# Lambda vectors loaded first, both one-hot look-ups of a head at once, and its selection in sixteen pieces between the dots

**Profile.** How to read it: one execution, slowest core, us unless ns; L and a number is a source line. 1 busy time by engine, 2 the same in 40 slices (tenths; PEclk the granted TensorE clock), 3 DMA queues, 4 the chain that set the end, 5 groups by cost and what they waited for, 6 DMA issues and landing times.

```text
span 1987.4 us, 24191 instructions
## 1 busy us (share of the span) xinstructions
PE 1680.9 (85%) x8090; PEld 871.3 (44%) x8090; DVE 1408.4 (71%) x3119; ACT 816.3 (41%) x2304; POOL 938.9 (47%) x825
## 2 busy tenths in 40 slices
PE   8996866776777888998889999789899978999776
PEld 5862326555544333463334445334444433345331
DVE  2778734655676878767877786887778687785766
ACT  0121223434223555444455544454555444443442
POOL 3888625666403444444434444444443444434541
PEclk9998977889878899999899999889999999988988
DMA  7553221222156999999999999999999999998996
GB/s 259 163 190 122 70 85 54 82 67 76 44 216 270 402 421 419 406 405 405 410 420 400 396 405 414 417 410 399 381 422 418 396 421 410 421 396 314 422 401 264
DMA packets 103337, 620.76 MB, mean 312 GB/s; under 512 B 12100, under 2 KB 15556, under 8 KB 36272
## 3 DMA queue, kind: packets, MB, share of 16 engines
q0 software_dynamic: 85792, 580.97, 73.3%
q1 hardware_dynamic: 17424, 38.27, 5.4%
HBM read 613.53 MB, written 5.59 MB: 312 GB/s over the span
## 4 chain that ended last, share of the span: by engine, by line
PE 31%; DMA 18%; DVE 15%; ACT 3%; issue 3%; POOL 0%; POOLq 0%; ACTq 0%; DVEq 0%
PE ps L1744 22%; DMA p_ring<-in_peer_uv_dram,p_idx 17%; DVE p_ring L1981 6%; PE ps L1691 4%; PE ps L1667 2%; PE ps L1637 1%; ACT p_dg L1860 1%; DVE share L1900 1%; DMA p_ring<-in_peer_uv_dram,p_idr 1%; ACT L1854 1%; ACT p_wgt L1856 1%; PE ps L1639 1%; DVE share L1885 1%; DVE p_junk L1889 1%; DVE share L1904 1%
## 5 line engine op out<-in xcount | busy, mean ns | idle before, releaser
L1744 PE MATMUL ps<-p_ring,p_dg 128*128 128x512 f32 x2048 | 984.1, 634 | 152.5 <-ACT p_dg L1860 145.2
L1577 POOL DMA_INDIRECT p_ring<-in_peer_uv_dram,p_idx x512 | 594.1, 1160 | 811.7 <-PE ps L1744 699.6
L1981 DVE CUSTOM_DVE_ANT_0 p_ring<-p_ring,share 128x1024 f32<-128x1024 f32 x512 | 616.4, 1225 | 288.0 <-DMA p_ring<-in_peer_uv_dram,p_idx 283.2
L1744 PEld LDWEIGHTS ps<-p_ring,p_dg 128*128 128x128 f32 x2048 | 400.8, 202 | 698.6 <-issue 443.4
L1854 ACT ACTIVATE p_gel<-p_dot 128x1 f32<-128x1 f32 x512 | 103.2, 202 | 592.3 <-DVE p_dot L1981 591.2
L1860 ACT ACTIVATE p_dg<-table_long,p_wgt 128x128 f32<-128x128 f32 x512 | 205.7, 402 | 16.7
L1856 ACT ACTIVATE p_wgt<-p_gel,p_gate 128x1 f32<-128x1 f32 x512 | 150.8, 295 | 16.6
L274 PE MATMUL ps<-xT,w_ring 128*128 128x268 f32 x448 | 103.5, 394 | 9.4 <-DMA xT<-in_xT_dram 6.8
L299 PE MATMUL ps<-w_ring,xT 128*128 128x512 f32 (+1 forms) x224 | 104.3, 622 | 5.4 <-ACT kv L401 5.4
L1142 POOL TENSOR_TENSOR w_out<-w_out,share 128x512 f32<-128x512 f32 x56 | 71.7, 1280 | 64.0 <-ACT share L1039 62.9
L274 PEld LDWEIGHTS ps<-xT,w_ring 128*128 128x128 f32 x448 | 86.2, 193 | 26.8 <-issue 6.7
(11 more groups left out here) (401 smaller groups left out, 1913.5 us busy)
## 6 DMA issues: line engine op xcount, KB each, us to landing
w_ring<-in_w_in_dram SPq DMA_DIRECT2D x5, 2048.0 KB, 10.0
p_ring<-in_peer_uv_dram,p_idx POOLq DMA_INDIRECT x512, 10.1
w_out<-in_w_out_dram SPq DMA_DIRECT2D x2, 2048.0 KB, 10.7
wq<-in_pk_wq_dram SPq DMA_DIRECT2D x1, 4096.0 KB, 13.9
xT<-in_xT_dram SPq DMA_DIRECT2D x4, 536.0 KB, 6.6
kv<-in_w_in_dram SPq DMA_DIRECT2D x1, 2048.0 KB, 12.4
w_out<-q_rows POOLq DMA_DIRECT2D x8, 256.0 KB, 3.5
share<-in_x_tok_dram SPq DMA_DIRECT2D x4, 512.0 KB
```

The source lines that it names most:

```text
L1577: pool.indirect_dma_start(out=dst, out_offset=None, in_=io[table], in_offset=bass.IndirectOffsetOnAxis(ap=at, axis=0)).then_inc(s_to, 16)
L1744: mm = pe.matmul(acc[:, a, :], dg[:, j % DG, :], Vr[:, j % R, a * 512:(a + 1) * 512], start=(at == 0), stop=(at == SLOTS - 1), skip_group_ ...
L1981: dve.tensor_tensor_reduce(Ur[:, r, :], Ur[:, r, :], x, 1.0, 0.0, ALU.mult, ALU.add, dot[:, j % RC:j % RC + 1]).then_inc(s_dot, 1)
```

**Old kernel.**

- median of 3 runs: 1989.55 us
- lowest, highest: 1984.99, 1993.37 us
- the profiled execution, its own time: 1989.54 us
- its span: 1987.4 us
- TensorE busy: 1680.9 us (85%)
- VectorE busy: 1408.4 us (71%)
- ScalarE busy: 816.3 us (41%)
- GpSimd busy: 938.9 us (47%)
- read and written in HBM: 613.53 MB, 5.59 MB
- chain of waits, share of the span: TensorE 31%, DMA 18%, VectorE 15%, ScalarE 3%

**Task.**

```python
lam = (jnp.exp(jnp.sum(lam_q1 * lam_k1)) - jnp.exp(jnp.sum(lam_q2 * lam_k2)) + lam_init)

q = (xt @ wq).reshape(blk, 8, 2, 64)
s = jnp.einsum('thcd,hckd->thck', q, subkeys)           # 8 heads, 2 x 128 keys
s1, i1 = lax.top_k(s[:, :, 0], 16)
s2, i2 = lax.top_k(s[:, :, 1], 16)
cand_s = s1[..., :, None] + s2[..., None, :]            # 256 candidates
cand_i = i1[..., :, None] * 128 + i2[..., None, :]
top_s, sel = lax.top_k(cand_s, 16)
idx = take_along_axis(cand_i, sel)                      # 128 experts for each token
gate = softmax(top_s)
act = gelu(einsum('thed,td->the', U[idx], xt))
out = einsum('the,thed->td', gate * act, V[idx])        # rows of 1024
```

**Modification.** In the second stage the lambda vectors are loaded first, on a semaphore of their own; the wait for all four loads, which stood ahead of the product `qkd`, is replaced by a wait for the lambda vectors ahead of their own use, and one for the other three loads ahead of the second tile. In the retrieval the two one-hot look-ups of a head (256 elements for each token, compare, multiply, sum) become one of 512 elements, and each of the four pieces of the selection is cut in quarters. For heads 2 to 7 (3 to 7 in the first tile) a quarter follows each dot of a group; other heads run their four quarters one after the other.

```diff
--- before.py
+++ after.py
@@ -634,7 +634,7 @@
         s_proj, s_gc = sem("proj"), sem("gc")
         s_first_pe, s_first_act, s_first_dve = sem("first_pe"), sem("first_act"), sem("first_dve")
         s_wout, s_wq, s_wf, s_vm = [sem(f"wout{i}") for i in range(2)], sem("wq"), sem("wf"), sem("vm")
-        s_ld, s_st = sem("ld"), sem("st")
+        s_ld, s_lam, s_st = sem("ld"), sem("lam"), sem("st")
         s_tr, s_trc = sem("tr"), sem("trc")
         s_A, s_Am = sem("A"), sem("Am")
         s_A0, s_X = sem("A0"), sem("X")
@@ -674,10 +674,10 @@
 
         @block.sync
         def _(sp):
+            sp.dma_start(lam4[:, :, :], io["lams"].partition_broadcast(P)).then_inc(s_lam, 16)
+            sp.dma_start(S0[:, :, :, :], io["state"]).then_inc(s_ld, 16)
             sp.dma_start(lnw[:, :], io["lnx_w"].partition_broadcast(P)).then_inc(s_ld, 16)
             sp.dma_start(lnb[:, :], io["lnx_b"].partition_broadcast(P)).then_inc(s_ld, 16)
-            sp.dma_start(S0[:, :, :, :], io["state"]).then_inc(s_ld, 16)
-            sp.dma_start(lam4[:, :, :], io["lams"].partition_broadcast(P)).then_inc(s_ld, 16)
             sp.wait_ge(s_so, 1)
             sp.dma_start(m.vtok[0:NMETA, NT, :], m.vmeta[:, :]).then_inc(s_vm, 16)
             sp.wait_ge(s_Y, NT + 1)
@@ -1289,10 +1289,10 @@
             own = c("one8")[0:NB].unsqueeze(2)
             link(dve.tensor_tensor(qk, m.qks[0:NB, 0, :], m.qks[0:NB, 1, :], ALU.mult))
             link(dve.tensor_reduce(qks[:, :], qk.rearrange("p (x d) -> p x d", d=DH), AX.X, ALU.add))
-            dve.wait_ge(s_ld, 64)
             link(dve.tensor_tensor(qkd, qks[:, :].unsqueeze(1).broadcast_to([NB, NB, 8]), own.broadcast_to([NB, NB, 8]), ALU.mult), s_nk)
             link(dve.memset(picked, 0.0))
             link(dve.memset(picked[:, NB - 1:NB], 1.0))
+            dve.wait_ge(s_lam, 16)
             for a in range(2):
                 link(dve.tensor_tensor(lamj, lam4[:, 2 * a, :], lam4[:, 2 * a + 1, :], ALU.mult))
                 link(dve.tensor_reduce(lam2[:, a:a + 1], lamj, AX.X, ALU.add))
@@ -1318,6 +1318,8 @@
                 link(dve.tensor_reduce(attB.rearrange("p g b h -> p (g b h)"), ps[:, 2, :].rearrange("p (x y) -> p x y", y=2), AX.X, ALU.add), s_att)
 
             for ti in range(NTL):
+                if ti == 1:
+                    dve.wait_ge(s_ld, 48)
                 prepare(ti)
                 chain(ti)
                 if ti:
@@ -1441,12 +1443,12 @@
         qT = junk[:, :].rearrange("p (k t) -> p k t", k=KT)
         st = m.st
         s = sb("s", [P, 2 * PKH, NKEY])
-        work = sb("work", [P, 256])
+        work = sb("work", [P, 512])
         vals = sb("vals", [P, 2, TOPK])
         ix = sb("ix", [P, 2, TOPK], U32)
         ixf = sb("ixf", [P, 2, TOPK])
         cand = sb("cand", [P, TOPK, TOPK])
-        eq = work[:, :].rearrange("p (a b) -> p a b", a=TOPK)
+        eq = work[:, :].rearrange("p (x a b) -> p x a b", x=2, a=TOPK)
         tv = sb("tv", [P, 2, TOPK])
         sel = sb("sel", [P, TOPK], U32)
         sab = sb("sab", [P, 2, TOPK], U32)
@@ -1904,14 +1906,18 @@
                     last = dve.tensor_tensor(x[:, cs], x[:, cs], ps[0:n, a, :], ALU.add)
                 link(last, s_to)
 
-            def top16(val, ind, src, n):
+            def top16(val, ind, src, n, quarter):
 
                 w = work[0:n, 0:src.shape[1]]
-                link(dve.max(val[:, 0:8], src))
-                dve.max_index(ind[:, 0:8], val[:, 0:8], src)
-                link(dve.match_replace(w, val[:, 0:8], src, -3.0e38))
-                link(dve.max(val[:, 8:16], w))
-                return dve.max_index(ind[:, 8:16], val[:, 8:16], w)
+                if quarter == 0:
+                    link(dve.max(val[:, 0:8], src))
+                if quarter == 1:
+                    dve.max_index(ind[:, 0:8], val[:, 0:8], src)
+                    link(dve.match_replace(w, val[:, 0:8], src, -3.0e38))
+                if quarter == 2:
+                    link(dve.max(val[:, 8:16], w))
+                if quarter == 3:
+                    link(dve.max_index(ind[:, 8:16], val[:, 8:16], w))
 
             def gates(t, h):
                 n = rows_at(t)
@@ -1922,38 +1928,50 @@
                                        ALU.mult), s_gate)
 
             def head(t, h, piece):
+                if beside_dots(t, h):
+                    return
+                for quarter in range(G):
+                    head_part(t, h, piece, quarter)
+
+            beside_dots = lambda t, h: t < NT and h >= (2 if t else 3)
+
+            def head_part(t, h, piece, quarter):
                 n = rows_at(t)
-                if piece == 0:
+                if piece == 0 and quarter == 0:
                     if h and (t or h > 1):
                         gates(t, h - 1)
                     elif h == 0 and t:
                         gates(t - 1, PKH - 1)
                 if t == NT and h == 1:
                     return
-                if piece == 0:
+                if piece == 0 and quarter == 0:
                     if t == 0 and h == 0:
                         dve.wait_ge(s_h0_act, 2)
                     elif h == (t == 0) or (h == 4 and t < NT):
                         dve.wait_ge(s_scc, 4 * t + (h // 2 + 2 if t < NT else 1))
                 if piece < 2:
                     x = piece
-                    link(top16(vals[0:n, x, :], ix[0:n, x, :], s[0:n, x * PKH + h if t < NT else x, :], n))
-                if piece == 1:
+                    top16(vals[0:n, x, :], ix[0:n, x, :], s[0:n, x * PKH + h if t < NT else x, :], n, quarter)
+                if piece == 1 and quarter == 3:
                     link(dve.tensor_copy(ixf[0:n], ix[0:n]))
                     link(dve.tensor_tensor(cand[0:n], vals[0:n, 0, :].unsqueeze(2).broadcast_to([n, TOPK, TOPK]),
                                            vals[0:n, 1, :].unsqueeze(1).broadcast_to([n, TOPK, TOPK]), ALU.add))
                 if piece == 2:
-                    link(top16(tv[0:n, h % 2, :], sel[0:n, :], cand[0:n].rearrange("p a b -> p (a b)"), n))
+                    top16(tv[0:n, h % 2, :], sel[0:n, :], cand[0:n].rearrange("p a b -> p (a b)"), n, quarter)
+                if piece == 2 and quarter == 3:
                     link(dve.tensor_scalar(nmax[0:n, h % 2:h % 2 + 1], tv[0:n, h % 2, 0:1], -1.0, None, ALU.mult), s_tv)
+                if piece == 3 and quarter == 0:
                     dve.tensor_scalar(sab[0:n, 0, :], sel[0:n, :], 4, None, ALU.logical_shift_right)
                     link(dve.tensor_scalar(sab[0:n, 1, :], sel[0:n, :], 15, None, ALU.bitwise_and))
                     link(dve.tensor_copy(sabf[0:n], sab[0:n]))
-                if piece == 3:
-                    for x in range(2):
-                        link(dve.tensor_tensor(eq[0:n], sabf[0:n, x, :].unsqueeze(2).broadcast_to([n, TOPK, TOPK]),
-                                               c("iota16")[0:n].unsqueeze(1).broadcast_to([n, TOPK, TOPK]), ALU.is_equal))
-                        link(dve.tensor_tensor(eq[0:n], eq[0:n], ixf[0:n, x, :].unsqueeze(1).broadcast_to([n, TOPK, TOPK]), ALU.mult))
-                        link(dve.tensor_reduce(ia[0:n, x, :], eq[0:n], AX.X, ALU.add))
+                if piece == 3 and quarter == 0:
+                    link(dve.tensor_tensor(eq[0:n], sabf[0:n].unsqueeze(3).broadcast_to([n, 2, TOPK, TOPK]),
+                                           c("iota16")[0:n].unsqueeze(1).unsqueeze(1).broadcast_to([n, 2, TOPK, TOPK]), ALU.is_equal))
+                if piece == 3 and quarter == 1:
+                    link(dve.tensor_tensor(eq[0:n], eq[0:n], ixf[0:n].unsqueeze(2).broadcast_to([n, 2, TOPK, TOPK]), ALU.mult))
+                if piece == 3 and quarter == 2:
+                    link(dve.tensor_reduce(ia[0:n], eq[0:n], AX.X, ALU.add))
+                if piece == 3 and quarter == 3:
                     link(dve.scalar_tensor_tensor(idx[0:n, t % 2, TOPK * h:TOPK * (h + 1)], ia[0:n, 0, :], float(NKEY), ia[0:n, 1, :],
                                                   ALU.mult, ALU.add), s_idx)
                     if t == 0 and h == 0:
@@ -1972,7 +1990,7 @@
                         dve.memset(qz, 0.0)
                     scale(0, t + 1, x, n, s_x1)
 
-            def dots(g, x):
+            def dots(g, x, t=None):
                 if G * g >= RC:
                     dve.wait_ge(s_gel, G * g - RC + G)
                 for j in range(G * g, G * g + G):
@@ -1980,9 +1998,14 @@
                     dve.wait_ge(s_row[r], 16 * (j // R + 1))
                     dve.tensor_tensor_reduce(Ur[:, r, :], Ur[:, r, :], x, 1.0, 0.0, ALU.mult, ALU.add,
                                              dot[:, j % RC:j % RC + 1]).then_inc(s_dot, 1)
+                    if t is not None:
+                        here = g - GR * t
+                        h, piece = 2 + here // 4, here % 4
+                        if h < PKH and (t or here >= 4):
+                            head_part(t, h, piece, j % G)
 
             def gather(t, part, grp):
```

(2 more changed lines are left out.)

**After the run.** Run time went down by 1.2%.

| | before | after |
|---|---|---|
| median of 3 runs | 1989.55 us | 1961.5 us |
| lowest, highest | 1984.99, 1993.37 us | 1957.59, 1973.02 us |
| ratio | | 0.9884, 95% interval 0.9838 to 0.9929 |
| span of the profiled execution | 1987.4 us | 1959.5 us |
| TensorE busy | 1680.9 us | 1661.8 us |

The kernel became 28 us faster in the medians, and the two spans differ by 27.9 us. Of these 2.5 us were there at the first gather (0.5 us of them gone again by the first dot); 25.9 us came from the first dot to the last: 12.5 us in the slots 0 to 448, 11.5 us in the sixteen slots from 448 on, 1.9 us behind them. A slot is one gather of 128 rows with its dot and its matmuls. TensorE, with the same 8090 matmuls, was busy for 19.1 us less.

The account below looks back on a forecast made before the run. Transfers were taken to set the retrieval's pace, with TensorE full where the next tile is projected. From 1989.55 us, 4.5 us for the second stage's start and 7 us for bursts gave 1978 us, range 1967 to 1990 us.

Parts of the forecast that it names:

- The wait for four loads goes: Start of second stage: VectorE's 9.41 us wait and TensorE's 4.96 us idle go, nearly all carried to first gather, minus 4.5 us.
- Shorter bursts, a sixth of the 47 us of lost rate: Retrieval, 14th to 38th slice: quarters make weights come more evenly and free the ring earlier, gaining 7 us.
- The slice of the span with only 314 GB/s: Retrieval: one of the places where TensorE is full projecting the next tile; most lost rate is not VectorE's.
- The work that one joined look-up saves: Retrieval: three operations replace six, saving some 0.5 us for each of 33 heads, nearly all turned into waiting.
- The strongest way to be slower: Retrieval: quarters delay second to fourth dots where TensorE is the bound, 12 us, giving 1997 us; slower by over 0.5%: 0.06.

**Why the time fell by 28 us and not by 11.5.**

The prediction's sum was 4.5 us for the wait at the start of the second stage and 7 us for shorter bursts of VectorE in the retrieval, 1978 us with a range of 1967 to 1990 us. The time was 1961.5 us. Both gains are there; the second was sized at about a quarter of what the retrieval gave in the traces (7 us against 25.9 us from the first dot to the last).

**The main cause.** The largest part of the gain comes from taking the pieces of the selection out of the place between two groups of dots, where they were added to other work of VectorE, and putting them between the dots. A piece is a quarter of the selection that a head needs; before, each group of four dots was followed by attention, norm and projection work of VectorE and, behind that, by one whole piece. In 77 of 512 places VectorE thus stayed away from the dots for over 3 us, 338.7 us in all, and the gathers ran at 409 GB/s over the first 448 of the 520 slots (a slot is one gather of 128 rows, with its dot and its matmuls), where free stretches run at 421. With the pieces cut in quarters behind the dots, and nothing else changed, the kernel took 1976.15 us beside 1987.56 us (ratio 0.994, 0.991 to 0.997), its trace had 31 such places, and the gathers ran at 415 GB/s. That the pieces left the place beside the other work is enough: with each piece whole, 2.1 to 2.9 us in one burst, but behind the second dot, and all else as in the full change, the kernel took 1962.03 us beside 1985.72 us (0.9889, 0.9856 to 0.9922), the same as the full change (0.9884). Cutting a piece in four was not needed. By the times, moving the pieces is about half of the gain (0.60% of 1.14%). The new order of the loads alone gave 0.27% and the joined look-ups alone 0.29%, each with an interval that reaches just past no change.

**How the place acts.** The experiments show that the place counts, and the traces show two things that go with it. First, rows came late less often: the waits for a row beyond the steady 1.3 us added up to 27.2 to 30.7 us in the three traces with the pieces in their old place, and to 7.6 to 11.5 us in the five with the pieces behind the dots. Second, TensorE was given a higher clock: the same matmuls kept it busy for 1192.0 to 1198.6 us from the first dot to the last in the three, and for 1177.0 to 1183.1 us in the five; the mean granted clock over the slots 0 to 448 was 0.95 in the three and 0.96 or 0.97 in the five. Between before and the full change that is 19.3 us of busy time (1198.6 and 1179.3 us), beside 6.6 us of idle time. Long waits of TensorE for a diagonal matrix, which is made from the dot, also became fewer: in the slots 0 to 448 there were 18 or 19 of 2.5 us and more in the three, and 9 to 15 in the five.

The clock is not only in the traces. It was 0.914 to 0.927 of full speed in all 37 runs of the kernel before that were made beside the experiments, and 0.925 to 0.943 in the 20 runs of the full change and its two variants (whole pieces behind the second dot, halves behind the second and fourth). Where the two meet, the times nearly do: the full change took 1973.02 and 1973.69 us at 0.925, and the kernel before 1973.34 and 1977.35 us at 0.927. So most of the gain comes together with the clock. A chain that fits is that long bursts make TensorE wait for its weights, its clock falls, and its slower matmuls free the ring late. One late row of the kernel before has these links in order: TensorE waited 3.15 us for a diagonal matrix up to 1411.6 us, stood at 0.50 from 1425 to 1430 us while busy throughout, and GpSimd waited 8.60 us for it before it could issue the next gather. No run held the clock fixed, so how much of the gain is the clock and how much is rows that come sooner by themselves is not shown.

**Step by step.**

- *The wait for four loads goes, minus 4.5 us.* Right in kind. TensorE, which had stood idle for 4.96 us there, gained 5.2 us at that point against the start of the stage (283.80 less 272.74 us, then 279.52 less 273.62). At the first gather 3.4 us of it were left in this pair of traces (340.1 and 336.7 us from the stage's start); over all traces the stretch took 340.0 to 343.6 us with the old order and 334.3 to 337.4 us with the new one, 5.4 us between the means, so the 4.5 us were well sized. In the pair, two steps on the way took longer than before: one of VectorE behind TensorE at the second tile (3.0 us from start to start and not 2.1), and one product of the states (2.10 us and not 0.69). With the loads alone changed the kernel was 0.27% faster, about 5.4 us, and the interval reaches just past zero.
- *Shorter bursts, a sixth of the 47 us of lost rate, 7 us.* This is the step that failed, by its size. The lost rate fell from 46.6 to 23.2 us, by half. The sixth came from no row (and a sixth of 47 us is 7.8 us, not 7); it rested on the reading that TensorE, not VectorE, was at its limit wherever the rate was low, and it left out that moving VectorE's work could change how fast TensorE goes, 19.3 us of its busy time here. The gain does lie in the place of the bursts; that they are evener and smaller, the other half of the reason given, was not needed. But the long bursts alone were 338.7 us, and in waits for gathers beyond 1.3 us there were 28.4 us to win, of which 17 were won.
- *The slice of the span with only 314 GB/s (the 37th of 40) belongs to TensorE, so shorter bursts do not touch it.* TensorE was full there, as said, but what follows from it is wrong. In three traces with the pieces in their old place (before, the loads alone, the joined look-ups alone) the slots 448 to 464 took 48.0 to 54.1 us; in five traces with the pieces behind the dots they took 40.7 to 45.9 us. The granted clock goes with it. Below are windows of the kernel before and then of the full change: the slots 0 to 448, and behind them three groups in which TensorE also projects the sample tokens, slots 452 to 456, 456 to 460 and 460 to 464. The columns are busy time of PE, PEld, DVE, ACT and POOL, granted clock, DMA share and GB/s.

```profile
core 0: us, PE busy (x) PEld busy (x) DVE busy (x) ACT busy (x) POOL busy (x), PEclk, DMA share, GB/s
620.00:1776.10 1156.10, 1030.91 (x2792) 469.40 (x2793) 904.87 (x2238) 570.38 (x1609) 516.64 (x445) 0.95 1.00 409
...
1787.40:1799.70 12.30, 12.30 (x45) 7.17 (x43) 6.98 (x19) 3.59 (x12) 4.45 (x4) 0.78 0.84 319
1799.70:1814.30 14.60, 14.60 (x53) 9.11 (x52) 7.67 (x20) 3.59 (x12) 4.50 (x4) 0.73 0.83 309
1814.30:1828.30 14.00, 14.00 (x53) 7.69 (x53) 7.57 (x16) 4.80 (x15) 4.76 (x4) 0.82 0.81 300
```

```profile
core 0: us, PE busy (x) PEld busy (x) DVE busy (x) ACT busy (x) POOL busy (x), PEclk, DMA share, GB/s
618.00:1761.60 1143.60, 1022.75 (x2797) 458.35 (x2798) 878.76 (x2151) 569.62 (x1607) 513.18 (x446) 0.97 1.01 414
...
1772.50:1782.50 10.00, 10.00 (x48) 6.42 (x47) 6.80 (x19) 3.60 (x12) 4.41 (x4) 1.00 1.01 420
1782.50:1792.40 9.90, 9.90 (x46) 6.38 (x45) 6.93 (x17) 3.71 (x13) 4.47 (x4) 0.89 1.00 407
1792.40:1802.30 9.90, 9.90 (x46) 5.72 (x46) 7.26 (x15) 3.83 (x13) 3.95 (x4) 0.94 0.92 354
```

TensorE counts as busy through all of these windows of four slots in both kernels. At a mean of 0.73 of 2.4 GHz, that is a good half of the window at 1.2 GHz, four slots and 32 matmuls of the projection took 14.6 us; at or near full clock they took 9.9 to 10.0 us, which is the pace of the transfers too. Eleven of the 28 us of the two profiled spans lie in these sixteen slots (52.2 and 40.7 us).

The Trainium skill ("TensorE: Matmul & The Clock Gate", Part 1) has the low level as the default and says that activity releases it. This case's traces agree for the most part: of 27 groups of four slots in the slots 0 to 448 of the kernel before in which the clock was below 0.95, 24 had 1.5 us or more of idle TensorE in them or in the group ahead, while of the other 85 groups 43 had. In the stretch above they do not agree as the profile counts it: the clock was 0.73 where TensorE was busy for 14.60 of 14.60 us. Why it falls there is not settled. Some 15 us ahead of the slots 448 on TensorE had waited 2.67 us for a diagonal matrix before and 1.60 us after; but with the loads alone changed that wait was 1.18 us and the clock fell to 0.77, with a whole piece behind the second dot it fell to 0.80 after a wait of 1.15 us, with the quarters alone to 0.76, and with half a piece behind the second and half behind the fourth dot it stayed at 1.00. One profile of each kernel cannot tell more.

- *The work that one joined look-up saves is nearly all turned into waiting.* Mostly right. With it alone 17.2 us of VectorE's work went and 14.6 us of waiting came; the times say 0.29%, with an interval that just reaches no change.
- *The strongest way to be slower: quarters delay the dots of a group, 0.1 us for each of 120 groups, 12 us.* It did not come, and only 92 groups have quarters between their dots. Work between two dots of one group fills a wait that was there anyway, since rows land some 2.5 us apart and a dot takes 1.2 us; with whole pieces in the middle of the group nothing was lost either.

**What to carry to other kernels.**

Where a ring of buffers feeds several engines and the transfers set the pace, ask how long the consumer stays away from the ring at a time, not how busy it is: list the work between two uses of the ring, and look at the sums beyond the slack. Move side work from the place where it adds to other side work into the gaps between single uses, where the engine waits anyway; finer cutting than that brought nothing here. When such a move pays more than expected, compare the granted clock and TensorE's busy time of the two kernels as well: here three quarters of what the retrieval gained (19.3 of 25.9 us) stood in TensorE's busy time and not in its waits. A rate that stands 3% below its best over a whole stage is worth splitting by cause before a share of it is written into a sum.

**What the runs showed of the hardware.**

The DMA gave 420 to 423 GB/s in windows of 40 us where nothing held it, and up to 428 in one of 10 us. The Trainium skill ("DMA: Bandwidth & Descriptors", Specifications) states 435 GB/s as the ceiling of the fabric and some 358 GB/s as the limit of HBM for a core; this trace agrees with the first and, with one core at work, stands well above the second.

The granted clock of TensorE fell to means of 0.73 to 0.83 over groups of 12 to 15 us in which the engine had no idle time, at the same place in all three kernels with the pieces between the groups (the slots 452 to 464). Of the five with the pieces behind the dots, two fell there to 0.76 and 0.80 in their lowest group, one to 0.89, and two stood at 1.00. Between the traces of before and of the full change, 11.5 us lie in these and the four slots ahead of them.

Within one kernel the runs with a lower mean clock were the longer ones: the kernel before took 1991.67 and 2000.76 us in its two runs at 0.914 and 1973.34 and 1977.35 us in its two at 0.927.
